# The feed-forward block's last down products and the turning of tokens after two layer norms, in another order

## The diff under test

The hidden values of the last feed-forward step go to the second halves of ehT_hi and ehT_lo, so they don't wait for the down product before. The last two down products are taken by token tile: 12 matmuls of the first for tile 0, 6 for tile 1, all 12 of the last one for tile 0 (then `ffn_tile`), the other 6, and the last 12. ScalarE makes xT_hi ahead of loading the next norm's parameters, and in the first norm between the w_hi copies; VectorE makes one w_lo pass or none ahead of the xT_lo quarters that the columns need. `keep_running(bank, n)` issues n matmuls of the bf16 identity with four copies of it (128 x 512), into a bank that is not in use: 20 and 11 at the first norm, 8, 19 and 7 at the second.

```diff
@@ -356,6 +356,8 @@
 
         hT_hi = ehT_hi[:, 0].rearrange("p k t -> p (k t)").rearrange("p (k t) -> p k t", k=2)
         hT_lo = ehT_lo[:, 0].rearrange("p k t -> p (k t)").rearrange("p (k t) -> p k t", k=2)
+        last_hi = ehT_hi[:, 1].rearrange("p k t -> p (k t)").rearrange("p (k t) -> p k t", k=2)
+        last_lo = ehT_lo[:, 1].rearrange("p k t -> p (k t)").rearrange("p (k t) -> p k t", k=2)
 
 
 
@@ -635,9 +637,9 @@
                 act.dma_start(ln_gb[:, 0], dram["ln_g"][n // 2][n % 2].partition_broadcast(P)).then_inc(sem("ln_loaded"), 16)
                 act.dma_start(ln_gb[:, 1], dram["ln_b"][n // 2][n % 2].partition_broadcast(P)).then_inc(sem("ln_loaded"), 16)
 
-            def turn_high(n):
-
-                for b in range(4):
+            def turn_high(n, quarters=range(4)):
+
+                for b in quarters:
                     t, q = b // 2, b % 2
                     act.wait_ge(sem("x_turned"), 4 * n + b + 1)
                     act.copy(xT_hi[:, 4 * q:4 * q + 4, t * P:(t + 1) * P], ps[:, b, :].rearrange("p (k t) -> p k t", k=4)
@@ -761,15 +763,20 @@
                 act.wait_ge(sem("ln_loaded"), 80)
                 return
             act.wait_ge(sem("out_proj"), 2)
-            for n in range(N0, N0 + CUT):
-                dense_high(n, n % RAW_D, n % CUT, n // RAW_D + 1)
+            n = N0
+            dense_high(n, n % RAW_D, n % CUT, n // RAW_D + 1)
+            turn_high(1, (0, 1))
+            n = N0 + 1
+            dense_high(n, n % RAW_D, n % CUT, n // RAW_D + 1)
+            turn_high(1, (2, 3))
             load_ln(1)
-            turn_high(1)
+            n = N0 + 2
+            dense_high(n, n % RAW_D, n % CUT, n // RAW_D + 1)
 
 
             def ffn_silu(b, step):
 
-                act.wait_ge(d_piece_used, 3 * step + (CUT + N0 + 2))
+                act.wait_ge(d_piece_used, 3 * step + (CUT + N0 + (1 if isinstance(step, int) else 2)))
                 act.activation(sg[:, b, :], ps[:, 2 * b, :], ACT.Silu).then_inc(sem("ffn_silu"), 1)
 
             with act.Fori(0, FSTEPS // 2) as i:
@@ -786,10 +793,12 @@
                 load_ln(2)
                 act.wait_ge(sem("ln_loaded"), 112)
                 return
-            for n in range(N1, N1 + CUT):
+            for n in range(N1, N1 + 2):
                 dense_high(n, n % RAW_D, n % CUT, n // RAW_D + 1)
+            turn_high(2)
             load_ln(2)
-            turn_high(2)
+            n = N1 + 2
+            dense_high(n, n % RAW_D, n % CUT, n // RAW_D + 1)
 
             for m, (kind, q) in enumerate(PROJ):
                 n = N1 + m + CUT
@@ -995,9 +1004,9 @@
                 dve.wait_ge(sem("x_turned"), 4 * n + 4)
                 dve.tensor_copy(xT[:, 4:8, P:2 * P], four(ps[:, 3, :])).then_inc(sem("xT_copied"), 1)
 
-            def turn_low(n):
-
-                for b in range(4):
+            def turn_low(n, quarters=range(4)):
+
+                for b in quarters:
                     t, q = b // 2, b % 2
                     ks = slice(4 * q, 4 * q + 4)
                     dve.wait_ge(sem("xT_hi_made"), 4 * n + b + 1)
@@ -1259,15 +1268,16 @@
             layer_norm(0, [(sem("out_tile"), 1), (sem("out_proj"), 2)])
             if limit < 2:
                 return
-            for n in range(N0, N0 + 2):
-                dense_low(n, n % RAW_D, n % CUT)
-            turn_low(1)
+            turn_low(1, (0, 1))
+            dense_low(N0, 0, 0)
+            turn_low(1, (2, 3))
+            dense_low(N0 + 1, 1, 1)
             dense_low(N0 + 2, 2, 2)
 
 
-            def ffn_h(b, step):
+            def ffn_h(b, step, hT_hi, hT_lo, behind):
                 dve.wait_ge(sem("ffn_silu"), step + 1)
-                dve.wait_ge(d_piece_used, 3 * step + (CUT + N0 + 2))
+                dve.wait_ge(d_piece_used, 3 * step + (CUT + N0 + behind))
                 dve.wait_ge(sem("ffn_h"), step + FIRST)
                 TTO(hT[:, :], sg[:, b, :], ps[:, 2 * b + 1, :], ALU.mult).then_inc(sem("ffn_h_full"), 1)
                 dve.wait_ge(sem("ffn_h_full"), step + 1)
@@ -1279,23 +1289,23 @@
             dve.sem_inc(sem("ffn_h"), FIRST)
             with dve.Fori(0, FSTEPS // 2) as i:
                 dense_low(6 * i + (N0 + 3), 3, 0)
-                ffn_h(0, 2 * i)
+                ffn_h(0, 2 * i, hT_hi, hT_lo, 2)
                 dense_low(6 * i + (N0 + 4), 4, 1)
                 dense_low(6 * i + (N0 + 5), 5, 2)
                 dense_low(6 * i + (N0 + 6), 0, 0)
-                ffn_h(1, 2 * i + 1)
+                ffn_h(1, 2 * i + 1, hT_hi, hT_lo, 2)
                 dense_low(6 * i + (N0 + 7), 1, 1)
                 dense_low(6 * i + (N0 + 8), 2, 2)
-            ffn_h(0, FSTEPS - 1)
+            ffn_h(0, FSTEPS - 1, last_hi, last_lo, 1)
             if limit >= 3:
-                for n in range(N1, N1 + 2):
-                    dense_low(n, n % RAW_D, n % CUT)
+                n = N1
+                dense_low(n, n % RAW_D, n % CUT)
             layer_norm(1, [(sem("ffn_tile"), 1), (d_piece_used, CUT + N1)])
             if limit < 3:
                 return
             turn_low(2)
-            n = N1 + 2
-            dense_low(n, n % RAW_D, n % CUT)
+            for n in range(N1 + 1, N1 + CUT):
+                dense_low(n, n % RAW_D, n % CUT)
 
 
             for m, (kind, q) in enumerate(PROJ):
@@ -1576,6 +1586,11 @@
         @block.tensor
         def _(pe):
             mm = pe.matmul
+
+            def keep_running(bank, n):
+
+                for _ in range(n):
+                    mm(ps[:, bank, :], identb[:, :], over_heads(identb[:, :], 4), start=True, stop=True)
 
             def turn_tile(n, t):
 
@@ -1851,7 +1866,9 @@
             pe.wait_ge(sem("mix_dn"), 2)
             output_part(1, 0).then_inc(sem("out_tile"), 1)
             output_part(1, 1).then_inc(sem("out_proj"), 1)
-            turn(1)
+            turn_tile(1, 0)
+            keep_running(2, 20)
+            turn_tile(1, 1)
             if limit < 2:
                 return
 
@@ -1860,36 +1877,51 @@
                 for b in range(4, 8):
                     mm(ps[:, b, :], identb[:, :], zerob[:, :], start=True, stop=False)
 
-            def ffn_down(n, c, step, close):
+            def ffn_rows(n, c, step, t, halves_, hi, lo, close):
                 pe.wait_ge(d_lo_made, n + (RAW_D + 1))
                 pe.wait_ge(sem("ffn_h"), step + (1 + FIRST))
                 whi, wlo = [w[:, c, :].rearrange("p (k n) -> p k n", k=2) for w in (w_hi, w_lo)]
-                for t in range(TT):
-                    ts_ = slice(t * P, (t + 1) * P)
-                    for h in range(2):
-                        cs = slice(512 * h, 512 * h + 512)
-                        for k in range(2):
-                            out_ap = ps[:, 4 + 2 * t + h, :]
-                            mm(out_ap, hT_hi[:, k, ts_], whi[:, k, cs], start=False, stop=False)
-                            mm(out_ap, hT_hi[:, k, ts_], wlo[:, k, cs], start=False, stop=False)
-                            last = mm(out_ap, hT_lo[:, k, ts_], whi[:, k, cs], start=False, stop=close and k == 1)
-                    if close and t == 0:
-                        last.then_inc(sem("ffn_tile"), 1)
-                last.then_inc(d_piece_used, 1)
-
+                ts_ = slice(t * P, (t + 1) * P)
+                for h in halves_:
+                    cs = slice(512 * h, 512 * h + 512)
+                    for k in range(2):
+                        out_ap = ps[:, 4 + 2 * t + h, :]
+                        mm(out_ap, hi[:, k, ts_], whi[:, k, cs], start=False, stop=False)
+                        mm(out_ap, hi[:, k, ts_], wlo[:, k, cs], start=False, stop=False)
+                        last = mm(out_ap, lo[:, k, ts_], whi[:, k, cs], start=False, stop=close and k == 1)
+                return last
+
+            def ffn_down(n, c, step):
+                ffn_rows(n, c, step, 0, (0, 1), hT_hi, hT_lo, False)
+                ffn_rows(n, c, step, 1, (0, 1), hT_hi, hT_lo, False).then_inc(d_piece_used, 1)
+
+            keep_running(4, 11)
             open_banks()
             pe.wait_ge(sem("xT_lo_made"), 8)
             columns(N0, 0, 0)
             columns(N0 + 1, 1, 1)
-            with pe.Fori(0, FSTEPS // 2) as i:
+            def ffn_pair(i):
                 columns(6 * i + (N0 + 2), 2, 2)
                 columns(6 * i + (N0 + 3), 0, 3)
-                ffn_down(6 * i + (N0 + 4), 1, 2 * i, False)
+                ffn_down(6 * i + (N0 + 4), 1, 2 * i)
                 columns(6 * i + (N0 + 5), 2, 0)
                 columns(6 * i + (N0 + 6), 0, 1)
-                ffn_down(6 * i + (N0 + 7), 1, 2 * i + 1, False)
-            ffn_down(N1 - 1, (N1 - 1) % CUT, FSTEPS - 1, True)
-            turn(2)
+
+            with pe.Fori(0, FSTEPS // 2 - 1) as i:
+                ffn_pair(i)
+                ffn_down(6 * i + (N0 + 7), 1, 2 * i + 1)
+            ffn_pair(FSTEPS // 2 - 1)
+            n, c, step = N1 - 2, (N1 - 2) % CUT, FSTEPS - 2
+            ffn_rows(n, c, step, 0, (0, 1), hT_hi, hT_lo, False)
```

(9 more changed lines are left out.)

## What the kernel has to compute

```python
def swiglu(x, w_gate, w_up, w_down):
    return (jax.nn.silu(x @ w_gate) * (x @ w_up)) @ w_down

for i in range(DEPTH):                      # DEPTH = 2
    if i % 2 == 0:
        mix = attn_deltanet_mixer(x, ...)
    else:
        mix = mamba2_mixer(x, ...)
    x = layer_norm(DEEPNORM_ALPHA * x + mix, ln_g[i, 0], ln_b[i, 0])
    if i % 2 == 0:
        ffn = swiglu(x, ffn_w_gate[j], ffn_w_up[j], ffn_w_down[j])   # hidden width 2816
    else:
        ffn = moe_swiglu(x, ...)
    x = layer_norm(DEEPNORM_ALPHA * x + ffn, ln_g[i, 1], ln_b[i, 1])
```

## Baseline

| | before |
|---|---|
| time, median of 3 runs | 1725.68 us (1724.7 to 1727.62) |
| profiled execution, its own time | 1725.76 us |
| its span | 1723.9 us |
| TensorE matmul busy | 1623.1 us (94%) |
| VectorE busy | 1292.0 us (75%) |
| ScalarE busy | 968.1 us (56%) |
| mean granted TensorE clock | 0.961 |
| chain that ended last, by engine | PE 85%, DVE 9%, ACT 3% |

### One profiled run, no edit

The page is one execution under the profiler, slowest core; times in us unless marked ns, Lnnn a source line. Parts: engine busy times, 40 slices in busy tenths (PEclk is TensorE's granted clock), DMA queues, the critical chain, the costliest instruction groups (busy, mean ns, idle before and its releaser), DMA issues.

```text
span 1723.9 us, 22538 instructions
## 1 busy us (share of the span) xinstructions
PE 1623.1 (94%) x8800; PEld 1386.3 (80%) x8800; DVE 1292.0 (75%) x1083; ACT 968.1 (56%) x826; POOL 38.2 (2%) x35
## 2 busy tenths in 40 slices
PE   7978989998899799899999999999999999999995
PEld 6868579997899677788888888888888888888884
DVE  4756355455677566698899888898998988998995
ACT  3323144443244552377777676776767776777772
POOL 3000000000100001000000000000000000000000
PEclk9988989999899998799999999999999999999997
DMA  9240145555454003699999999999999999999990
GB/s 329 74 143 1 50 156 186 191 175 169 132 175 159 25 25 138 220 379 363 349 362 367 349 365 345 359 359 344 362 369 337 362 368 336 371 361 344 367 342 26
DMA packets 210749, 441.01 MB, mean 256 GB/s; under 512 B 7172, under 2 KB 57568, under 8 KB 210656
## 3 DMA queue, kind: packets, MB, share of 16 engines
q1 hardware_dynamic: 208656, 434.42, 70.6%
q10 hardware_dynamic: 1440, 4.78, 0.8%
q0 software_dynamic: 560, 0.48, 0.1%
HBM read 438.61 MB, written 1.05 MB: 255 GB/s over the span
## 4 chain that ended last, share of the span: by engine, by line
PE 85%; DVE 9%; ACT 3%; issue 1%; POOL 1%; DMA 0%; POOLq 0%; ACTq 0%; DVEq 0%
PE ps L2059 18%; PE ps L2061 18%; PE ps L2060 18%; PE ps L1614 4%; PE ps L1615 4%; PE ps L1616 4%; DVE w_lo L1011 2%; PE ps L1607 2%; DVE arena L1040 2%; PE ps L2054 1%; PE ps L2084 1%; ACT w_hi L651 1%; PE ps L1873 1%; PE ps L1874 1%; PE ps L1875 1%
## 5 line engine op out<-in xcount | busy, mean ns | idle before, releaser
L1422 DVE TENSOR_TENSOR w_lo<-raw,w_hi 128x2048 fp32r<-128x2048 f32 x252 | 577.2, 2291 | 90.3 <-ACT w_hi L867 86.0
L867 ACT CAST w_hi<-raw 128x2048 fp32r<-128x2048 f32 x252 | 482.6, 1915 | 174.8 <-PE ps L2061 160.4
L2059 PE MATMUL ps<-w_hi,xg_hi 128*128 128x512 f32 x672 | 269.2, 401 | 4.6 <-DVE xg_lo L1479 3.4
L2061 PE MATMUL ps<-w_hi,xg_lo 128*128 128x512 f32 x672 | 263.4, 392 | 0.0
L2060 PE MATMUL ps<-w_lo,xg_hi 128*128 128x512 f32 x672 | 262.6, 391 | 0.0
L1011 DVE TENSOR_TENSOR w_lo<-raw,w_hi 128x2048 fp32r<-128x2048 f32 (+1 forms) x73 | 164.4, 2260 | 125.7 <-ACT w_hi L651 125.5
L1614 PE MATMUL ps<-xT_hi,w_hi 128*128 128x256 f32 x768 | 221.2, 288 | 12.9 <-DVE w_lo L1011 7.7
L1615 PE MATMUL ps<-xT_lo,w_hi 128*128 128x256 f32 x768 | 220.4, 287 | 0.0
L1616 PE MATMUL ps<-xT_hi,w_lo 128*128 128x256 f32 x768 | 220.2, 287 | 0.0
L651 ACT CAST w_hi<-raw 128x2048 fp32r<-128x2048 f32 (+1 forms) x73 | 136.4, 1876 | 146.6 <-PE ps L1616 95.5
L1422 DVE TENSOR_TENSOR xT_lo<-raw,xT_hi 128x2048 fp32r<-128x2048 f32 x84 | 192.3, 2289 | 31.6 <-ACT xT_hi L867 31.2
(11 more groups left out here) (366 smaller groups left out, 2269.9 us busy)
## 6 DMA issues: line engine op xcount, KB each, us to landing
raw<-in_moe_w_gate SPq DMA_DIRECT2D x112, 1024.0 KB, 5.6
raw<-in_moe_w_up SPq DMA_DIRECT2D x112, 1024.0 KB, 6.6
raw<-in_moe_w_down SPq DMA_DIRECT2D x112, 1024.0 KB, 6.1
raw<-in_ssm_w_in SPq DMA_DIRECT2D x20, 1024.0 KB, 5.3
raw<-in_ffn_w_gate SPq DMA_DIRECT2D x11, 1024.0 KB, 5.4
raw<-in_ffn_w_up SPq DMA_DIRECT2D x11, 1024.0 KB, 5.3
raw<-in_ffn_w_down SPq DMA_DIRECT2D x11, 1024.0 KB, 4.9
raw<-in_even_w_in SPq DMA_DIRECT2D x10, 1024.0 KB, 14.1
```

The source lines that it names most:

```text
L867: act.copy(e_hi((n + 2 * odd) % CUT_E), raw[:, i, :]).then_inc(sem("hi_made"), 1)
L1422: TTO(e_lo(c), raw[:, n % RAW, :], e_hi(c).bitcast(F32), ALU.subtract).then_inc(lo_made, 1)
L2059: mm(out_ap, hi, whi, start=start, stop=False)
L2061: return mm(out_ap, lo, whi, start=False, stop=stop)
```

## On the chip

Run time stayed within half a per cent, down by 0.36%.

| | before | after |
|---|---|---|
| median | 1725.55 us (10 runs, 1723.14 to 1731.73) | 1718.29 us (10 runs, 1716.84 to 1723.13) |
| ratio | | 0.9964, 95% interval 0.9954 to 0.9973 |
| profiled execution, its own time | 1725.76 us | 1721.98 us |
| its span | 1723.9 us | 1720.1 us |

What follows compares the result with a forecast made beforehand. Bound: chains of waits that leave TensorE around both layer norms. Gains of 6.1 + 1.5 + 1.6 us at the second and 2.0 + 2.8 at the first, 14 us less 0.5, gave 1712.2 us, 8 in 10 between 1708.5 and 1717.5.

Steps and rivals of the forecast that it cites:

- the 13.5 us forecast: Whole kernel: 6.1 + 1.5 + 1.6 us at the second norm, 2.0 + 2.8 at the first, less 0.5 for loose ends.
- The last down product and the norm of tile 0: Second norm: silu and splits (2.5 us) hide behind the previous down product, tile 0 goes first; norm starts 6.1 us earlier.
- The turned copies after the second norm: Behind the second norm: tile 0's copies fall inside the norms, two quarters follow, about 2.6 us instead of 4.1; gain 1.5 us.
- One w_lo pass out of the path at the first norm: Between first norm and columns: one w_lo pass leaves the path, 2.2 us less a little for order, counted as 2.0 us.
- the moved w_lo passes fit: Moved w_lo passes: each takes 2.3 us, a column product 5.8 us, so they fit.
- The clock at the norms: Columns behind both norms: identity products keep TensorE running, saving low-clock costs of 2.8 us after the first, 1.6 after the second.
- Later stages wait for TensorE or move along: Everything behind the norms: later stages wait for TensorE or move along; no separate size given.
- The forecast of the other side: Norms: identity products at low clock (0.43 us each), second turns 3 us late, ScalarE and VectorE behind: about 1731 us; slower 0.02.

## Review

### Why the prediction was wrong, and where it was right

**The main cause.** The change brings the first state product of the Mamba-2 scan 13.1 us forward, close to the 13.5 us forecast (14.2 in the traces, of which 1.15 us was there before the first changed instruction). Half of that is lost in one stretch: the state products, bound by TensorE, took 21.2 us at the low clock instead of 12.4 at the high one, and at the norm behind the output projection the lead was 7.7 us, or 6.5 without the 1.15; the medians differ by 7.3. Nine identity products (bf16, 128 x 512) in TensorE's 2.3 us wait just ahead of the state products kept the clock up and took the changed kernel from 1717.88 to 1707.98 us; the same nine left the kernel before at 1725.58 against 1725.87.

**The last down product and the norm of tile 0: right.** Forecast were 6.1 us, by hiding silu and the splits and by taking tile 0 first. The second norm began 11.7 us earlier, and the down products ahead of it (409.74 before, 404.05 after) were 5.7 us earlier already: 6.0 us.

**The turned copies after the second norm: right.** Forecast were 1.5 us, as only two quarters are left to copy behind the norm. The columns began 13.06 us earlier and the norm 11.70: 1.4 us.

**One w_lo pass out of the path at the first norm: right.** Forecast were 2.0 us. The feed-forward columns began at 227.93 instead of 231.29, and less the 1.15 us that is 2.2. The forecast also had the moved w_lo passes fit at 2.3 us each: at the second norm three took 11.1 us (425.39 to 436.50), one of them 6.7 while a GpSimd instruction ran, and TensorE was busy 4.95 and 5.00 us of 5 there all the same.

**The clock at the norms: right, a little high.** Forecast were 2.8 us behind the first norm and 1.6 behind the second, by identity products that keep TensorE running. The granted clock is 1.00 behind both, and the lead grew by 2.3 us from the feed-forward columns to the last but one down product and by 1.2 from the Mamba-2 columns to the state products. Taking the 65 identity products out again cost more than that: 2.0 us up to the second norm and 4.7 from there to the state products, where the low clock came back twice. That run took 1738.38 us, as TensorE also waited 4.13 and 4.32 us in the expert loop; no run tests whether those waits have to do with the products.

**"Later stages wait for TensorE or move along": wrong, the step that failed.** Summing the local gains to 13.5 us took all that follows as a rigid body. The scan isn't one: whether its state products get the high clock depends on when they come. A ScalarE copy of 0.6 us ahead of the scan moved the state products of the kernel before by 0.3 us, and they fell to the low clock, 21.0 us instead of 12.4; the time went from 1727.56 to 1732.13 us. Two copies of 1 us each brought the changed kernel's back to the high clock, 12.4 us. Counted from the last rise of the clock ahead of them, the state products that began after 22.2, 23.0 and 23.2 us had the high clock and those after 23.6 and 23.7 us the low one, whichever kernel it was. The page "TensorE: Matmul & The Clock Gate" of the Trainium skill says, in its section "What's actually happening", that the chip watches TensorE's activity in a free-running window: "it doesn't reset when your kernel starts". These runs agree: after the same wait of 2.3 us the same work, a fraction of a microsecond later, gets the other level.

**The forecast of the other side** (identity products that run late at the low clock, and VectorE falling behind, 1731 us) didn't come about: 20 of them took 4.5 us at the first norm and ended before the second tile was normed.

**What stays open.** With the two copies ahead of its scan the changed kernel took 1717.33 us, 10.2 less than the kernel before on that chip; without them it was 8.0 less on another, and the intervals overlap. In the traces 4.0 us show at the norm behind the output projection: the stretch itself was 8.8 us shorter, it began 2.6 us later, and TensorE waited 1.81 us for a w_lo pass behind it, as in every trace with the high clock there. Whether the rest of the 4.0 us was lost in the expert block or the two chips differ isn't known. On a second chip the kernel before took 1730.66 us and a variant with five more identity products 1726.3; that the kernel before had the low clock in its state products there is likely, as its mean granted clock was 0.954 to 0.959 against 0.958 to 0.964 on the first chip, but there is no trace of it.

### What to carry to other kernels

Price a change twice: by the rows where it acts, and by every later stretch in which TensorE is both the bound and thinly used, because a shift of a microsecond can change its clock by a factor of two. Here the profile of before showed it as a window with TensorE about half busy (2.57 us of 5), followed by one in which it was the whole chain. The cure here was nine spare matmuls in that wait, worth 9.9 us; they are worth trying as soon as an earlier gain does not arrive. Follow one milestone per stage through both traces, from a common start, before asking what a change was worth.

### What the runs showed of the hardware

- A wait of only about 2.3 us, with TensorE busy 2.57 us of 5 around it, was followed by the low clock in five of the eight traces that have it, and by the high clock in three; filled with nine identity products it was followed by the high clock in both. The state products didn't lift the low clock: TensorE was busy 5.00 us of every 5 at 0.50, for over 20 us, and the clock rose at 621.6 us, when the output projection's 512-column products had run since 619.0. At 1.00 the state products take 12.4 us, at 0.50 21.2.
- Where the expert loop comes round, TensorE stands still for 0.6 to 2.2 us in all ten traces, 0.61 us in the kernel before. The changed kernel without its identity products has a second wait five matmuls further on, 4.13 and 4.32 us at two turns in its one trace, and the profile finds nothing that ended it ("issue"). In the Trainium skill, the page "Runtime: NRT & Kernel Launch", section "Instruction fetch mechanics", says that after a taken branch to a target that isn't at hand, execution can't go on until the target has been fetched. The first wait stands where such a branch would be; no run varied the loop or the place of the code, so the cause of neither wait is shown.
- One and the same kernel, the one before, had medians of 1725.87, 1730.66 and 1727.56 us on three chips, so a difference of some us between variants is only read within one chip.
